# Five weight units loaded during attention, the mask product in one rounded pass, and the second gate rows six steps later

## The chip, the cores and the metric

The kernel runs as one program on the 8 cores of a Trainium2 chip. Each core computes 64 of the 512 tokens and reads nearly all weights for itself; nothing is exchanged between cores. The metric is the device time in microseconds (us) of the slowest core, as the median of repeated runs.

PE is the matrix engine, DVE the vector engine, ACT the scalar engine, POOL the GpSimd engine, and SP the engine that here only issues transfers. Each takes its own instructions in order, and they wait for each other on semaphores. 16 DMA engines per core move the data.

## The reference

One layer of a streaming encoder, float32, 512 tokens of width 2048. The first half of the layer mixes tokens through a recurrence (`y_rwkv`, 1024 columns) and a latent attention (`y_mla`, 8 heads of 128 columns); the second half is a gated MLP with a causal convolution of width 3.

```python
h = rms_norm(x, g_pre_mix) * (1 + scale_m) + shift_m
p = h @ w_in
o = concat([y_rwkv(p), y_mla(p)]) @ w_out          # w_out 2048 x 2048
x = x + gate_m * rms_norm(o, g_post_mix)
h = rms_norm(x, g_pre_ffn) * (1 + scale_f) + shift_f
u = h @ w_ffn_up                                    # 2048 x 11264
o = (gelu(gate(conv(u))) * val(conv(u))) @ w_ffn_down   # 5632 x 2048
x = x + gate_f * rms_norm(o, g_post_ffn)
```

Inside the attention a query sees the keys of its own and of earlier chunks of 64 tokens: `s = where(q_chunk >= k_chunk, s, -inf)` ahead of the softmax.

## The kernel before

The program has three stages, each closed by a barrier of all engines: `stage_mix` (norm, input projection and recurrence, to 694 us), `stage_attention` (to 785 us) and `stage_ffn` (the output projection `w_out`, then the MLP, to the end).

**The stream.** The weights of `stage_ffn` are 148 units of 1 MB: 16 of `w_out`, then 11 groups of 8 units of `w_up` and, one group behind, 4 units of `w_down`. They pass through 16 slots of 1 MB; unit n goes to slot n % 16 (`SLOT_OF`). `load_stream` (L1317) issues one on SP's queue and counts it on the slot's own semaphore; PE waits for that in `loaded(n)`. Slots 0 to 7 lie in the work area, and SP loads units 0 to 7 at the start of `stage_attention`. The other eight lie over tiles that the attention still uses: slots 8 to 11 over `z` (8 and 9 over the rows that the group norm of `y_rwkv` works in), 12 and 13 over the key and value up-projections `wk` and `wv`, 14 and 15 over the end of the area of `h`, where slot 14 covers part of the query up-projection `wq`. SP loads units 8 to 15 when `stage_ffn` begins. From unit 16 on it waits until PE has used unit n - 16:

```python
for n in range(EARLY_SLOTS, UNITS):
    if n >= SLOTS:
        sp.wait_ge(s["used"], n - SLOTS + 1)
    load_stream(sp, m, d, n)
```

**Attention.** PE makes the projections of keys (8 banks), queries (3) and values (8), counted in `proj`; ACT copies each bank out (`evac`, L1518). Beside them DVE norms `y_rwkv` in place in `z` (L1582 to L1589, five passes counted in `gn_scaled`). Then come 8 heads. `scores(h)` adds three products into one bank: `q`·`k` (L1466), the rotary part `qh`·`kr` (L1467) and the mask (L1469), where `early` (128x128, in the constants) times `late` (128x512, loaded into the last row of `z`) puts -1e30 on what a query may not see. DVE takes the row maximum (L1594), ACT the exponential (L1525), DVE divides (L1602), PE transposes (L1482), ACT copies the transposed weights (L1539), PE multiplies with the values (L1491). `scores(h + 2)` stands between the transposes of head h and its product with the values.

**Start of `stage_ffn`.** ACT issues five transfers of vectors (L1849 to L1853), the last `x_halo`. PE runs 16 steps k of the output projection, each with 4 products of 512 columns on the own tokens (L1709) and 4 on the two halo tokens (L1758). Behind step 2 it lays out the gate's rows in banks 4 to 6 (`mod_rows`, L1722, and `mod_rows_halo`, L1731). DVE multiplies them with the landed vectors (`gate_m`, L1933 and L1934). Behind step 6 PE waits for `gate_m` and lays out the second gate's rows in banks 4 and 5 (L1722 again). After step 15 come a norm, a residual and a turn of the tokens into columns, then the groups of the MLP: 8 steps `up`, and from the second group on 2 steps `down` of the group before, a turn, 2 more `down`.

Of the kernel before, what the change touches and what calls it, by code (L numbers as in the profile page):

```python
# [15 lines left out]
F32 = mybir.dt.float32  # L16
F32R = mybir.dt.float32r
I32 = mybir.dt.int32
ALU = mybir.AluOpType
ACT = mybir.ActivationFunctionType  # L20
# [3 lines left out]
P = 128  # L24
D = 2048
T = 512
# [26 lines left out]

SLOTS = 16
EARLY_SLOTS = 8
SUNIT = D
FGROUPS = FF // T
UPU = KD // 2
# [166 lines left out]
def con(m, name, n=None):  # L225

    at = CON[name]
    return m["con"][:, at:at + (n or P)]
# [1088 lines left out]
def load_stream(eng, m, d, n):  # L1317
    eng.dma_start(m["stream"][SLOT_OF(n)], stream_source(d, n)).then_inc(m["stream_loaded"][SLOT_OF(n)], 16)


def stage_attention(nc, mem, m, d):


    NT, NH = LATQ + LATKV + 1, 8
    names = ("squared", "sum", "root", "rstd", "lat", "tables", "swapped_k", "rot_k", "loaded_q", "loaded_k",
             "loaded_v", "masks", "proj", "evac", "swapped", "rot", "score", "max", "neg", "exp", "inv", "prob",
             "turned", "pt", "out", "y", "zeroed", "gn_mean", "gn_dev", "gn_sq", "gn_var", "gn_root", "gn_inv",
             "gn_scaled")

    with nc.cleanup_on_exit(), ExitStack() as ctx:  # L1330
        s = {n: nc.alloc_semaphore("at_" + n) for n in names}
        k, at = mem.put("at_k", [P, NH, T], F32, mem.h)
        v, at = mem.put("at_v", [P, T // P, NH * P], F32, at)
        wq, at = mem.put("at_wq", [P, LATQ, 12 * P], F32, at)
        q, at = mem.put("at_q", [P, NH, QB], F32, at)
        qh, at = mem.put("at_qh", [P, NH, QB], F32, at)
# [15 lines left out]
        y, gate, bonus = m["y_rwkv"], m["rwkv_gate"], m["rwkv_bonus"]  # L1352
        dev, dev_sq, gstd = (z[:, 2 * n:2 * n + 2, :].rearrange("p a n -> p (a n)")[:, 0:NPAIR * NT_OWN]
                             .rearrange("p (i t) -> p i t", t=NT_OWN) for n in range(3))
        small, _ = mem.put("at_small", [P, 2 * NH], F32, mem.work + EARLY_SLOTS * SUNIT * 4)
        nmax, den = small[:, 0:NH], small[:, NH:2 * NH]
        cos, sin = tables[:, 0, :], tables[:, 1, :]
        raw = z[:, 8:8 + NT, :]
# [30 lines left out]
        @blk.sync  # L1389
        def _(sp):  # L1390
            sp.dma_start(wk[:], d["w_k"]).then_inc(s["loaded_k"], 16)
            sp.dma_start(wq[:], d["w_q"]).then_inc(s["loaded_q"], 16)
            sp.dma_start(wv[:], d["w_v"]).then_inc(s["loaded_v"], 16)
            sp.dma_start(late, d["late"]).then_inc(s["masks"], 16)
            for n in range(EARLY_SLOTS):
                load_stream(sp, m, d, n)

            sp.wait_ge(s["masks"], 16)

        @blk.gpsimd  # L1400
# [3 lines left out]
        @blk.tensor  # L1404
        def _(pe):
            for n in range(2):
                pe.matmul(gn_bank(n), con(m, "heads"), y[:, GN[n], :], start=True, stop=True).then_inc(s["gn_mean"], 1)
            for t in range(NT - 1):
                pe.wait_ge(s["squared"], t + 1)
                n = t // LATQ  # L1410
                mm = pe.matmul(bank[n][:, span(n)], con(m, "ones"), sq[:, t, span(n)], start=t in (0, LATQ),
                               stop=t in (LATQ - 1, NT - 2))
                if t in (LATQ - 1, NT - 2):
                    mm.then_inc(s["sum"], 1)
            pe.matmul(bank[2][:], con(m, "swap"), raw[:, NT - 1, :], start=True, stop=True)\
              .then_inc(s["swapped_k"], 1)
            for n in range(2):
                pe.wait_ge(s["gn_sq"], n + 1)
                pe.matmul(gn_bank(n), con(m, "heads"), dev_sq[:, GN[n], :], start=True,
                          stop=True).then_inc(s["gn_var"], 1)  # L1420

            def banked(n):

                if n == 3:
                    pe.wait_ge(s["gn_root"], 2)
                if n >= 4:
                    pe.wait_ge(s["evac"], n - 3)
                return bank[PROJ[n % 4]]

            pe.wait_ge(s["loaded_k"], 16)  # L1430
            pe.wait_ge(s["lat"], LATKV)
            for h in range(NH):
                b = banked(h)
                for c in range(LATKV):
                    mm = pe.matmul(b[:], wk[:, c, h * P:(h + 1) * P], lat[:, LATQ + c, :], start=c == 0,
                                   stop=c == LATKV - 1)
                mm.then_inc(s["proj"], 1)

            pe.wait_ge(s["loaded_q"], 16)
            pe.wait_ge(s["lat"], LATQ + LATKV)  # L1440
            for n in range(3):
                b = banked(NH + n)
                for j in range(4):
                    w0 = (4 * n + j) * P
                    for c in range(LATQ):
                        mm = pe.matmul(b[:, j * P:(j + 1) * P], wq[:, c, w0:w0 + P], lat[:, c, OWN],
                                       start=c == 0, stop=c == LATQ - 1)
                mm.then_inc(s["proj"], 1)
            pe.wait_ge(s["loaded_v"], 16)
            for t in range(T // P):  # L1450
                for half in range(2):
                    b = banked(NH + 3 + 2 * t + half)
                    for c in range(LATKV):
                        mm = pe.matmul(b[:], lat[:, LATQ + c, t * P:(t + 1) * P], wv[:, c, half * T:(half + 1) * T],
                                       start=c == 0, stop=c == LATKV - 1)
                    mm.then_inc(s["proj"], 1)
                if t == 0:
                    pe.wait_ge(s["evac"], NH + 3)
                    pe.matmul(bank[6][:], con(m, "swap"), qr[:], start=True, stop=True).then_inc(s["swapped"], 1)

            def scores(h):
                b = bank[h % 3]
                if h >= 3:

                    pe.wait_ge(s["exp"], h - 2)
                pe.matmul(b[:], q[:, h, :], k[:, h, :], start=True, stop=False)  # L1466
                pe.matmul(b[:], qh[:, h, :], kr, start=False, stop=False)  # L1467

                pe.matmul(b[:], con(m, "early"), late, start=False, stop=True).then_inc(s["score"], 1)  # L1469

            pe.wait_ge(s["evac"], NPROJ)
            pe.wait_ge(s["rot"], 4)
            pe.wait_ge(s["rot_k"], 3)
            pe.wait_ge(s["masks"], 16)
            scores(0)
            scores(1)
            for h in range(NH):
                pe.wait_ge(s["prob"], h + 1)
                if h >= 2:
                    pe.wait_ge(s["pt"], h - 1)  # L1480
                for c in range(4):
                    mm = pe.transpose(pt_bank(h)[:, c * P:(c + 1) * P], pr[:, h % 2, c * P:(c + 1) * P],  # L1482
                                      con(m, "ident"))
                mm.then_inc(s["turned"], 1)
                if h + 2 < NH:
                    scores(h + 2)
                pe.wait_ge(s["pt"], h + 1)
                if h >= 2:
                    pe.wait_ge(s["y"], h - 1)
                for c in range(4):  # L1490
                    mm = pe.matmul(out_bank(h)[:, 0:QB], v[:, c, h * P:(h + 1) * P],  # L1491
                                   pt[:, h % 2, c * P:(c + 1) * P], start=c == 0, stop=c == 3)
                mm.then_inc(s["out"], 1)

        @blk.scalar
        def _(act):
# [31 lines left out]
            def keep_result(h):  # L1528
                act.wait_ge(s["out"], h + 1)
                act.activation(y_mla[:, h, :], out_bank(h)[:, OWN0 - Q0:QB], ACT.Copy).then_inc(s["y"], 1)  # L1530

            act.wait_ge(s["rot"], 4)
            exponents(0)
            exponents(1)
# [79 lines left out]
def stage_ffn(nc, mem, m, d, out):  # L1614
# [11 lines left out]
    with nc.cleanup_on_exit(), ExitStack() as ctx:  # L1626
# [59 lines left out]
        @blk.sync  # L1686
        def _(sp):
            for n in range(EARLY_SLOTS, UNITS):
                if n >= SLOTS:
                    sp.wait_ge(s["used"], n - SLOTS + 1)  # L1690
                load_stream(sp, m, d, n)
            for i in range(NB):
                sp.wait_ge(s["x2"], i + 1)
                for h in range(2):
                    sp.dma_start(out[:, cols(2 * i + h)], x1[HALF[h], cols(i)]).then_inc(m["stored"], 16)
            sp.wait_ge(m["stored"], 16 * QUADS)
# [7 lines left out]
        def _(pe):  # L1704
# [47 lines left out]
            for k in range(KD):  # L1752
                loaded(k)
                of_rows(k, y(k)[:, OWN], k == 0, k == KD - 1)
                if k == 0:
                    pe.wait_ge(s["yh"], 2)
                for j in range(QUADS):
                    mm = pe.matmul(bank[2][quad(j), :], yh[:, k, :], stream[SLOT_OF(k)][:, cols(j)], start=k == 0,  # L1758
                                   stop=k == KD - 1)
                mm.then_inc(s["used"], 1)  # L1760
                if k == 2:
                    mod_rows(2 * KD, 4)
                    mod_rows_halo(2 * KD, 6)
                if k == 6:
                    pe.wait_ge(s["gate_m"], NB + 1)
                    mod_rows(5 * KD, 4)
            total(TOTAL, 0, 2, "sq", "total")
# [347 lines left out]
```

## Time and profile before

| what | us |
|---|---|
| median of 3 runs (1241.23, 1241.32, 1246.84) | 1241.32 |
| the profiled execution, its device time | 1243.68 |
| its span on the slowest core (core 1), first to last instruction | 1241.9 |
| spans of the eight cores | 1229.2 to 1241.9 |
| PE busy on core 1 | 1095.0 (88%) |
| data moved by core 1's DMA engines | 312.44 MB, 252 GB/s over the span |

The profiled execution lies 2.4 us above the median, and 1.8 us of its device time lie outside the span. Starts are us from the first instruction of core 1. The granted clock of PE is 1.00 at its upper level (2.4 GHz) and 0.50 at its lower (1.2 GHz). A DMA share of 1.00 means that all 16 DMA engines moved data all the time. The profile gives a transfer as a chain piece from its issue to its landing, so a long piece is mostly the time in the queue.

### The profile page before, as it was taken

The numbers are of one execution on the slowest core, as the hardware profiler recorded it, in microseconds if no ns is written. First come the engines' busy times: TensorE is split into PE (matmuls) and PEld (weight loads), VectorE is DVE, ScalarE is ACT, GpSimd is POOL, SyncE is SP. The second block draws the span as 40 slices with busy tenths as digits, with TensorE's granted clock in tenths as the row PEclk, the third lists the DMA queues.
The fourth block names the chain that finished last, engine by engine and source line by source line (L and its number), as shares of the span: only waits on it lengthen the run. The fifth ranks groups of instructions, "written<-read, shape, count | busy, mean of one in ns | idle before, by whom it ended". The sixth has DMA issues, their size and how long they took to land. (4 is left out here: it accounts for less than half of the span.)

```text
span 1241.9 us, 24634 instructions; the slowest of 8 cores (1229.2 to 1241.9 us)
## 1 busy us (share of the span) xinstructions
PE 1095.0 (88%) x11046; PEld 609.4 (49%) x11046; DVE 554.3 (45%) x892; ACT 318.1 (26%) x622; POOL 133.0 (11%) x65
## 2 busy tenths in 40 slices
PE   4477778999998999999887799977999999998885
PEld 1233346767685777777665465323333333332231
DVE  6756654777876778787753323012111111111012
ACT  3211115334342434344232223002111111111002
POOL 0411002311211111211223000000000000000000
PEclk9788889999998999999986699987999999999999
DMA  9999966365745465655652580699999999999996
GB/s 296 310 319 338 341 212 186 115 202 171 249 178 188 163 210 192 214 207 186 221 173 100 177 289 1 200 346 342 330 343 343 324 345 339 335 342 337 340 340 220
DMA packets 47945, 312.44 MB, mean 252 GB/s; under 512 B 5344, under 2 KB 5344, under 8 KB 15584
## 3 DMA queue, kind: packets, MB, share of 16 engines
q1 hardware_dynamic: 46976, 308.24, 73.9%
q10 hardware_dynamic: 864, 2.62, 0.7%
q8 instruction: 87, 1.43, 0.4%
q14 instruction: 18, 0.15, 0.0%
HBM read 309.79 MB, written 1.05 MB: 250 GB/s over the span
## 5 line engine op out<-in xcount | busy, mean ns | idle before, releaser
L748 DVE CUSTOM_DVE_ANT_0 work<-work,vec 128x2048 f32<-128x2048 f32 x96 | 244.7, 2555 | 49.4 <-DMA work<-in_w_mod 49.4
L1994 DVE SCALAR_TENSOR_TENSOR ff_gate<-banks,vec,ff_gate 128x64 f32<-128x64 f32 x88 | 24.4, 277 | 320.3 <-ACT ff_val L1901 320.2
L534 POOL TENSOR_TENSOR w_lo<-w_raw,w_hi 128x1024 fp32r<-128x1024 f32 x42 | 105.7, 2520 | 437.0 <-ACT w_hi L554 437.0
L1069 PE MATMUL banks<-h_hi,w_hi 128*128 128x512 f32 x272 | 118.7, 436 | 3.5 <-DVE z L733 1.8
L1069 PE MATMUL banks<-h_hi,w_lo 128*128 128x512 f32 x272 | 117.4, 432 | 0.0
L1069 PE MATMUL banks<-h_lo,w_hi 128*128 128x512 f32 x272 | 111.3, 409 | 0.0
L1041 PE MATMUL banks<-piece,work 128*128 128x320 f32 x128 | 52.5, 569 | 47.0 <-DVE work L754 47.0
L1795 PE MATMUL banks<-work,ff_h 128*64 128x512 f32 x352 | 86.8, 614 | 2.7 <-DMA work<-in_w_up 2.1
L1890 ACT ACTIVATE ff_u<-banks 128x512 f32<-128x512 f32 x11 | 6.6, 597 | 252.8 <-PE banks L1802 252.8
L1041 PEld LDWEIGHTS banks<-piece,work 128*128 128x128 f32 x128 | 30.5, 248 | 71.6 <-DVE work L754 40.7
L1069 PEld LDWEIGHTS banks<-h_hi,w_hi 128*128 128x128 f32 x272 | 52.2, 192 | 17.4 <-issue 7.3
L1045 PE MATMUL banks<-work,piece 128*128 128x512 f32 x128 | 60.6, 617 | 0.0
L1069 PEld LDWEIGHTS banks<-h_lo,w_hi 128*128 128x128 f32 x272 | 52.2, 192 | 14.6 <-issue 3.9
L1069 PEld LDWEIGHTS banks<-h_hi,w_lo 128*128 128x128 f32 x272 | 52.1, 192 | 13.6 <-issue 1.6
L1709 PE MATMUL banks<-work,ff_hid 128*64 128x512 f32 x192 | 45.2, 601 | 6.8 <-DMA work<-in_w_down 5.5
L1795 PE MATMUL banks<-stream_z,ff_h 128*64 128x512 f32 x192 | 48.0, 621 | 2.9 <-DMA stream_z<-in_w_up 2.9
L554 ACT ACTIVATE w_hi<-w_raw 128x1024 fp32r<-128x1024 f32 x42 | 44.2, 1056 | 21.7 <-PE banks L1045 12.8
L922 DVE COPY_PREDICATED work<-con,banks 128x512 f32<-128x512 int32 x32 | 24.1, 752 | 53.7 <-PE banks L1012 53.7
L1802 PE MATMUL banks<-work,ff_h_halo 128*32 128x256 f32 x704 | 47.4, 387 | 0.0
L1795 PEld LDWEIGHTS banks<-work,ff_h 128*64 128x64 f32 x352 | 22.2, 138 | 47.7 <-issue 42.6
L563 ACT ACTIVATE work<-z,mod,gs 128x512 f32<-128x512 f32 x16 | 13.0, 814 | 118.8 <-DVE gs L874 114.6
L657 ACT ACTIVATE z<-banks 128x512 f32<-128x512 f32 x32 | 19.1, 598 | 93.9 <-PE banks L1012 93.9
(304 smaller groups left out, 1626.6 us busy)
## 6 DMA issues: line engine op xcount, KB each, us to landing
work<-in_w_mod SPq DMA_DIRECT2D x96, 1024.0 KB, 7.3
work<-in_w_up SPq DMA_DIRECT2D x44, 1024.0 KB, 32.2
stream_z<-in_w_up SPq DMA_DIRECT2D x24, 1024.0 KB, 28.1
work<-in_w_down SPq DMA_DIRECT2D x24, 1024.0 KB, 28.7
w_raw<-in_w_in SPq DMA_DIRECT2D x42, 512.0 KB, 5.7
piece<-in_pieces SPq DMA_DIRECT2D x16, 896.0 KB, 11.3
stream_late<-in_w_up SPq DMA_DIRECT2D x10, 1024.0 KB, 26.0
stream_spare<-in_w_up SPq DMA_DIRECT2D x10, 1024.0 KB, 26.4
```

The source lines that it names most:

```text
L534: pool.tensor_tensor(m["w_lo"][:, u % 2, :], m["w_raw"][:, u % 2, :], m["w_hi"][:, u % 2, :].bitcast(F32), ALU.subtract).then_inc(s["lo_re ...
L554: act.activation(m["w_hi"][:, u % 2, :], m["w_raw"][:, u % 2, :], ACT.Copy).then_inc(s["hi_ready"], 1)
L657: act.activation(by_head(X), of_heads(3, 4 * CH), ACT.Copy).then_inc(s["xe"], 1)
L748: dve.tensor_tensor_reduce(buf[:, u % MSLOTS, :], buf[:, u % MSLOTS, :], silu[:], 1.0, vec(m, "b_mod", c), ALU.mult, ALU.add, accum_out=m[ ...
L922: dve.copy_predicated(by_head(TQ[l]), int_masks(f"m{LEVELS[l]}"), of_heads(3, 0)).then_inc(s["t"], 1)
L1041: pe.matmul(bank[3 + j][:, 0:OCOLS], h[:, OWN], w[:, j * OCOLS:(j + 1) * OCOLS], start=n == 0, stop=n == KD - 1)
L1045: mm = pe.matmul(b[:], w[:, at_:at_ + P], h, start=n == 0, stop=n == KD - 1)
L1069: mm = pe.matmul((b_k if j < 2 else b_v)[:], w[:, u % 2, i * P:(i + 1) * P], h[:, k_, :], start=k_ == 0 and n % 3 == 0, stop=k_ == KD - 1 ...
L1709: mm = pe.matmul(bank[i][HALF[h], :], lhs, stream[SLOT_OF(n)][:, cols(2 * i + h)], start=first, stop=last)
L1795: pe.matmul(bank[b][HALF[h], :], h2[:, k, :], w[:, cols(2 * x + h)], start=k == 0, stop=k == KD - 1)
L1802: mm = pe.matmul(bank[b_halo][quad(j), 0:T // 2], h2_halo[:, k, :], w[:, at_:at_ + T // 2], start=k == 0, stop=k == KD - 1)
L1994: dve.scalar_tensor_tensor(out=tile[:, j, :], in0=tokens(j)[:, b, off:off + CH], scalar=conv(n, w + tap), in1=tile[:, j, :], op0=ALU.mult, ...
```

## The change

Three edits. (1) SP issues five units in `stage_attention` behind the first eight, each behind a wait: unit 12 after the last key projection, 14 after the last query projection, 8 and 9 after the last pass of the group norm, 13 after the last value projection. The loop of `stage_ffn` leaves them out. (2) ACT copies `late` and `early` into two new float32r tiles after the last copy of the projections; PE's mask product reads these, stands first of the three, and waits for the copies. (3) The second gate's rows are laid out behind step 12 in place of step 6.

```diff
+OVER_GN, OVER_WK, OVER_WV, OVER_WQ = (8, 9), 12, 13, 14
@@ stage_attention
+        late_r, at = mem.put("at_late", [P, T], F32R, at)
+        early_r, at = mem.put("at_early", [P, P], F32R, at)
@@ sync
             for n in range(EARLY_SLOTS):
                 load_stream(sp, m, d, n)
-
+            sp.wait_ge(s["proj"], NH)
+            load_stream(sp, m, d, OVER_WK)
+            sp.wait_ge(s["proj"], NH + 3)
+            load_stream(sp, m, d, OVER_WQ)
+            sp.wait_ge(s["gn_scaled"], 5)
+            for n in OVER_GN:
+                load_stream(sp, m, d, n)
+            sp.wait_ge(s["proj"], NPROJ)
+            load_stream(sp, m, d, OVER_WV)
             sp.wait_ge(s["masks"], 16)
@@ tensor, scores(h)
-                pe.matmul(b[:], q[:, h, :], k[:, h, :], start=True, stop=False)
-                pe.matmul(b[:], qh[:, h, :], kr, start=False, stop=False)
-
-                pe.matmul(b[:], con(m, "early"), late, start=False, stop=True).then_inc(s["score"], 1)
+                pe.matmul(b[:], early_r[:], late_r[:], start=True, stop=False)
+                pe.matmul(b[:], q[:, h, :], k[:, h, :], start=False, stop=False)
+                pe.matmul(b[:], qh[:, h, :], kr, start=False, stop=True).then_inc(s["score"], 1)
...
-            pe.wait_ge(s["masks"], 16)
+            pe.wait_ge(s["mask_kept"], 2)
@@ scalar, ahead of the heads
+            act.wait_ge(s["masks"], 16)
+            act.activation(late_r[:], late, ACT.Copy).then_inc(s["mask_kept"], 1)
+            act.activation(early_r[:], con(m, "early"), ACT.Copy).then_inc(s["mask_kept"], 1)
@@ stage_ffn, sync
             for n in range(EARLY_SLOTS, UNITS):
+                if n in (*OVER_GN, OVER_WK, OVER_WV, OVER_WQ):
+                    continue
@@ stage_ffn, tensor
-                if k == 6:
+                if k == 12:
                     pe.wait_ge(s["gate_m"], NB + 1)
                     mod_rows(5 * KD, 4)
```

The order of SP's transfers at the border of the two stages, before and then with the change (line numbers are one higher there; the two rows UNCONDITIONAL_BRANCH are the barrier; `stream_late` is the memory of slots 12 and 13, `stream_spare` of 14 and 15, `stream_z` of 8 to 11):

```order
122 L1318 DMA work<-in_w_out 128x2048 x8
123 L1330 UNCONDITIONAL_BRANCH
124 L1686 UNCONDITIONAL_BRANCH
125 L1318 DMA stream_z<-in_w_out 128x2048 x4
126 L1318 DMA stream_late<-in_w_out 128x2048 x2
127 L1318 DMA stream_spare<-in_w_out 128x2048 x2
128 L1318 DMA work<-in_w_up 128x2048 x8
```

```order
122 L1319 DMA work<-in_w_out 128x2048 x8
123 L1319 DMA stream_late<-in_w_out 128x2048
124 L1319 DMA stream_spare<-in_w_out 128x2048
125 L1319 DMA stream_z<-in_w_out 128x2048 x2
126 L1319 DMA stream_late<-in_w_out 128x2048
127 L1331 UNCONDITIONAL_BRANCH
128 L1700 UNCONDITIONAL_BRANCH
129 L1319 DMA stream_z<-in_w_out 128x2048 x2
130 L1319 DMA stream_spare<-in_w_out 128x2048
131 L1319 DMA work<-in_w_up 128x2048 x8
```

Five of the eight transfers behind the barrier now stand ahead of it; three (units 10, 11 and 15) are left.

On PE, around the second layout of gate rows in the output projection, before (L1709 and L1758 are a step's two rows, L1722 the layout) and then with the change (L1725, L1774 and L1738 are the same lines):

```order
1432 L1709 MATMUL banks<-work 64x512 x4
1433 L1758 MATMUL banks<-work,ff_yh 32x512 x4
1434 L1722 MATMUL banks<-con,mod 64x128 x16
1435 L1709 MATMUL banks<-work 64x512 x4
1436 L1758 MATMUL banks<-work,ff_yh 32x512 x4
1437 L1709 MATMUL banks<-stream_z,y_mla 64x512 x4
1438 L1758 MATMUL banks<-stream_z,ff_yh 32x512 x4
```

```order
1444 L1725 MATMUL banks<-stream_late,y_mla 64x512 x4
1445 L1774 MATMUL banks<-stream_late,ff_yh 32x512 x4
1446 L1738 MATMUL banks<-con,mod 64x128 x16
1447 L1725 MATMUL banks<-stream_late,y_mla 64x512 x4
1448 L1774 MATMUL banks<-stream_late,ff_yh 32x512 x4
1449 L1725 MATMUL banks<-stream_spare,y_mla 64x512 x4
1450 L1774 MATMUL banks<-stream_spare,ff_yh 32x512 x4
```

The layout, and the wait ahead of it, moved from behind step 6 (slot 6, in the work area) to behind step 12 (the first of the two slots of `stream_late`).

## Rows read from the trace of the kernel before

**Rows 1.** Busy time of core 1 by stretch; columns stand in the first line
```profile
core 1: us, PE busy (x) PEld busy (x) DVE busy (x) ACT busy (x) POOL busy (x), PEclk, DMA share, GB/s
670.60:697.80 27.20, 21.61 (x116) 13.35 (x117) 7.80 (x8) 6.50 (x18) 7.22 (x4) 0.50 0.10 29
748.50:785.10 36.60, 32.26 (x144) 19.77 (x144) 11.88 (x32) 12.68 (x33) 0.00 (x0) 1.00 0.00 1
...
889.00:1084.00 195.00, 195.00 (x1482) 69.06 (x1476) 23.01 (x106) 23.02 (x67) 0.00 (x0) 1.00 1.00 338
1084.00:1242.00 158.00, 133.14 (x952) 44.69 (x948) 17.66 (x73) 17.88 (x50) 0.00 (x0) 0.98 0.93 316
```

**Rows 2.** Chain that ended last: start, length, and what each piece is
```profile
788.29 24.28 DMA ff_x_halo<-in_x_halo
...
1200.39 30.39 DMA work<-in_w_down
```

**Rows 3.** Timeline of the attention: start, length, instruction, idle time before it
```profile
746.19 0.71 DVE L1589 TENSOR_TENSOR work<-z,work 128x528 f32<-128x528 f32 x1
...
747.88 0.60 ACT L1518 ACTIVATE at_v<-banks 128x512 f32<-128x512 f32 x1 [1.12 <-PE banks L1454]
...
748.53 1.12 PE L1466 MATMUL banks<-at_k,at_q 128*128 128x512 f32 x2 [0.69 <-ACT at_v L1518]
...
755.51 0.66 PE L1482 MATMUL banks<-con,at_pr 128*128 128x128 f32 x4 [1.56 <-DVE at_pr L1602]
...
763.82 1.02 PE L1466 MATMUL banks<-at_k,at_q 128*128 128x512 f32 x2
...
765.53 1.02 PE L1469 MATMUL banks<-z,con 128*128 128x512 f32 x2
...
766.39 1.05 PE L1491 MATMUL banks<-at_pt,at_v 128*128 128x128 f32 x8
...
767.72 1.02 PE L1466 MATMUL banks<-at_k,at_q 128*128 128x512 f32 x2
```

**Rows 4.** Timeline of PE in `stage_mix`: products of float32r tiles, 512 columns
```profile
598.59 0.50 PE L1069 MATMUL banks<-h_hi,w_lo 128*128 128x512 f32 x1
598.92 0.39 PE L1069 MATMUL banks<-h_hi,w_hi 128*128 128x512 f32 x1
```

**Rows 5.** ACT's groups by shape: count, busy us, mean ns, idle before
```profile
L569 ACT ACTIVATE h_hi<-work 128x512 fp32r<-128x512 f32 x16 | 9.8, 615 | 0.5 <-DVE work L754 0.5
...
L1500 ACT ACTIVATE at_sq<-z 128x128 f32<-128x128 f32 x4 | 0.9, 297 | 4.9 <-PEq L331 4.9
```

**Rows 6.** Timeline of PE in the output projection
```profile
793.76 1.97 PE L1722 MATMUL banks<-con,mod 128*64 128x128 f32 x32
...
802.40 1.94 PE L1709 MATMUL banks<-work 128*64 128x512 f32 x8
...
805.26 1.94 PE L1709 MATMUL banks<-work 128*64 128x512 f32 x8
...
814.54 3.30 PE L1722 MATMUL banks<-con,mod 128*64 128x128 f32 x32 [6.34 <-DVE ff_gate_m_halo L1934]
```

**Rows 7.** Timeline of SP: issues of the stream (merged, with its waits)
```profile
889.97 8.92 SPq L1318 DMA_DIRECT2D stream_z<-in_w_up  x4
```

**Rows 8.** Line L1318, the single issue at 890.0 us: issue to landing
```profile
DMA to landing us min/median/max: 8.7/8.7/8.7
```

**Rows 9.** Line L1318, the single issue at 911.9 us (unit 48)
```profile
DMA to landing us min/median/max: 11.0/11.0/11.0
```

**Rows 10.** Line L1318, the single issue at 785.1 us (unit 8), queue empty
```profile
DMA to landing us min/median/max: 8.2/8.2/8.2
```

**Rows 11.** Line L465, 96 loads of 1 MB in `stage_mix`
```profile
DMA to landing us min/median/max: 4.8/7.3/28.7
```

**Rows 12.** Stretches after the issue at 785.13 us: length, clock, DMA share, GB/s
```profile
786.10:787.10 1.00, 1.00 0.00 0
787.10:788.10 1.00, 1.00 0.66 139
```

More of the change, by code:

```diff
@@ L1327, in stage_attention @@
              "turned", "pt", "out", "y", "zeroed", "gn_mean", "gn_dev", "gn_sq", "gn_var", "gn_root", "gn_inv",
-             "gn_scaled")
+             "gn_scaled", "mask_kept")
     with nc.cleanup_on_exit(), ExitStack() as ctx:
@@ L1354, in stage_attention @@
                              .rearrange("p (i t) -> p i t", t=NT_OWN) for n in range(3))
-        small, _ = mem.put("at_small", [P, 2 * NH], F32, mem.work + EARLY_SLOTS * SUNIT * 4)
+        small, at = mem.put("at_small", [P, 2 * NH], F32, mem.work + EARLY_SLOTS * SUNIT * 4)
+        late_r, at = mem.put("at_late", [P, T], F32R, at)
+        early_r, at = mem.put("at_early", [P, P], F32R, at)
+        assert at <= m["persist"]
         nmax, den = small[:, 0:NH], small[:, NH:2 * NH]
```

## The prediction

> **What bounds the kernel now.** I read the busy time by stretch first. From 889 us on, the DMA share is 1.00 at 338 GB/s, and in the last 158 us PE is busy for 133 only, although its clock is 0.98 of full [rows 1]. So the weight stream, and not PE, sets the end. The chain of waits says the same: its last long piece is a `w_down` transfer that lands at 1200.39 + 30.39 = 1230.8 us, 11.1 us ahead of the end of the span, and only the last products and the final norm follow [rows 2]. One unit of 1 MB (1.0486 MB) takes 1.0486 / 338 GB/s = 3.10 us of the stream. What counts is therefore how early the stream starts, and that it never runs dry.
>
> Where does it run dry today? In the heads of the attention, 748.5 to 785.1 us, the DMA share is 0.00 [rows 1]: units 0 to 7 have landed, and units 8 to 15 are issued only behind the barrier, at 785.13. That is free room for 36.6 / 3.10, some eleven units.
>
> Two other places matter. In the heads PE sets the pace: from the first score product of one head to that of the next are 763.82 to 767.72, 3.90 us, and the rows in between follow each other without a wait [rows 3]. And in the output projection PE waits 6.34 us for `gate_m` [rows 6], which waits for the `x_halo` vector; that transfer takes 24.28 us from its issue, behind the stream's units [rows 2].
>
> **The five early units.** They remove 5 x 3.10 = 15.5 us of transfers from the stretch in which the stream is the bound, and put them where the share is 0.00. They are on time: the last two conditions, the group norm's last pass and the last value projection, are met at 746.9 and before 748.0 [rows 3]. From there five units need 15.5 us at most, with 37 us until the barrier. Behind SP's new waits stand only its other new issues and the barrier; nobody else waits for SP, so the waits cost nothing. If the cover were gone, the five would land in the stretch of today and the gain would be lost, no more.
>
> **The mask product.** A float32 score product takes half of 765.53 - 763.82, and the mask product 766.39 - 765.53: 0.86 us each [rows 3]. A float32r product of the same size takes 598.92 - 598.59 = 0.33 us as the first of its run [rows 4], which is its place here, between products of another type. That saves 0.53 per head; 0.86 is the most that can be saved. Six heads (2 to 7) are scored inside the loop that PE paces: 6 x 0.53 = 3.2 us. Against it stand two roundings on ACT: 0.62 us for 128x512 into float32r and 0.30 for 128x128 [rows 5]. They come after the last copy of the values, which ends at 748.48 and which PE waits for to begin [rows 3], so nothing hides them: scores(0) begins 0.9 us later and ends 0.9 - 0.53 = 0.4 later. The first transposes wait for the chain behind that score (1.56 us of wait, [rows 3]), so I let all of the 0.4 through. The sum A = 3.2 - 0.4 = 2.8 us by which the attention ends earlier. Its ends: -0.4, if the loop were paced by another engine, and 6 x 0.86 = 5.2.
>
> **The second gate rows.** From step 6 to step 12 PE has six more steps of 805.26 - 802.40 = 2.87 us in hand, 17.2 us against a wait of 6.34 [rows 6], and five units fewer stand in the queues beside the vectors. So the whole 6.34 goes. After that wait PE laid out the rows in 3.30 us; the same layout behind step 2, with PE busy ahead of it, took 1.97 [rows 6]. Without the wait I take the short one: B = 6.34 + 1.33 = 7.7 us by which the output projection ends earlier, 6.3 if the layout stays slow. What is late next is the norm behind step 15, which nothing here changes. DVE's second gate product now follows step 12 with three steps of PE to cover it.
>
> **Where the gain is given back.** The stream cannot run ahead of the slots: unit n needs PE to be done with unit n - 16. Today the queue is deep at the start of the MLP only because it starts late. The sharpest place is unit 40, released by the first unit of the second MLP group: it is issued at 889.97 [rows 7] and lands 8.7 us later, at 898.7 [rows 8]. Its release comes earlier by what PE gains, A + B = 10.5 us: at 879.5. Left to itself the stream would land it at 898.7 - 15.5 - 2.8 = 880.4, one us after its issue, which cannot be. So the stream is dry there, and the landing is the issue plus L, the time of a lone 1 MB transfer on an empty queue. After the issue at 785.13 no byte moved until about 787.4 (0.66 of the stretch from 787.1 is busy, [rows 12]): 2.3 us, and 3.10 for the bytes, so L = 5.4 us. The bounds are the shortest 1 MB load of the trace, 4.8 [rows 11], and unit 8 after the barrier, 8.2, which shared the engines with ACT's vectors [rows 10]. I take 5.4, since unit 40 has no such company. The Trainium skill, page "DMA: Bandwidth & Descriptors", section "Anatomy of one DMA", gives a fixed 2.0 us plus bytes at 436 GB/s, by which L would be an estimated 4.4 us and the gain 1 us larger; the shortest load here, 4.8 us, took longer than that.
>
> Unit 40 lands at 879.5 + 5.4 = 884.9 instead of 898.7: **13.8 us earlier**. From there on the stream holds that lead. At unit 48 the landing was 11.0 us behind the issue [rows 9], 5.6 more than L, and the stream gains on PE's releases only 13.8 - 10.5 = 3.3 us. Later the releases run ahead (2.87 us or less per unit against 3.10). At the end PE has 25 us of idle time in its last stretch [rows 1], about 11 of them in the closing norm, and the stream takes away 3.3 of the rest. So the stream stays the bound, and 13.8 us go through to the end.
>
> **The sum.** The span goes from 1241.9 to 1228.1 us, the profiled execution's 1243.68 to 1229.9. The median of the runs is 2.4 us below that execution, so I subtract from it: 1241.32 - 13.8 = 1227.5 us. If unit 40's release did not bind at all, the gain would be 15.5 + 2.8 = 18.3 (1223.0). With L at 8.2 and B at 6.3 it is 9.6 (1231.7); with A at -0.4 as well, 6.4 (1234.9).
>
> **Rivals.** *An engine instead of the stream.* If the heads turn out to be paced by the chain of ACT and DVE once PE is faster, A falls to -0.4 and the gain to 10.6: 1230.7 us. If PE sets the end, the gain is A + B = 10.5: 1230.8 us. Against the first speaks that PE needs 3.4 us per head even then; against the second its idle time at the end [rows 1].
>
> *The units are not early.* If SP's waits released late, or the five transfers finished no sooner, the stream would start with unit 8 as today, DMA share 1.00 to the end, and B would be hidden behind it: only A is left, 1238.5 us. Against it: the conditions are met at 746.9 and 748.0 [rows 3].
>
> *Slower: the clock in the heads.* PE now waits some 1.6 us ahead of scores(0), where it waited 0.69 [rows 3]. Should the granted clock fall to 0.50 there and stay for the whole stage, PE's 32.26 busy us [rows 1], less 8 x 0.53, would grow by 28 us, and the kernel would end at 1227.5 + 28 = 1255.5 us. This decides only if the low clock holds for 27.6 us, when the 13.8 us are used up. For it: a stretch of 27 us at 0.50 stands at the end of `stage_mix`, where PE was busy for 21.61 of 27.20 us [rows 1]. Against it: PE waited 1.56 us at 755.51 as well [rows 3], and the clock of the stretch is 1.00 [rows 1].
>
> **How the numbers follow.** Forecast with its own bounds 0.80; an engine as the bound 0.12; units not early 0.05; slower clock 0.03. A measurement of this kernel tells about 0.5% from no change, 6.2 us: faster means below 1235.1. The first two cases lie there but for the edge at 1234.9: faster 0.91. The third is "same", with that edge: 0.06. Slower: 0.03. The range reaches from just under the case without a dry stream, 1222, to 1233, which holds both engine rivals and all of the forecast but the sum of all low ends.
>
> **What would show it.** Right: the stretch of the heads moves some 5 MB where it moved none; the mask product takes 0.33 us or less, and a head some 3.4; no wait for `gate_m` and no `x_halo` in the chain; the output projection ends some 7.7 us sooner after the barrier; around the first two groups of the MLP the DMA share falls below 1.00 for some us, and the chain still ends in `w_down` transfers. Wrong: PE's last stretch without idle time (PE is the bound), a head still at 3.9 us, a granted clock of 0.50 in the heads, or a stream dry for longer than the 4.5 us that the sum gives back (18.3 - 13.8).

## The result and the profile after

The four runs give a median of 1233.85 us after 1242.66 us before. One of the four, 1324.05 us, was a slow run and is left out of the ratio; without it the median is 1232.26 us. The ratio is 0.9911 (0.9887 to 0.9936): 11.1 us faster, between 8.0 and 14.0. The forecast was 13.8 us, a ratio of 0.9889, and a range of 1222 to 1233 us, so the measurement lies near the range's upper end. In a second comparison, on another chip, the ratio was 0.9899 (0.9873 to 0.9924), with the forecast inside.

The profiled execution took 1235.43 us, with a span of 1233.6 on core 5, 8.3 us less than before. Its attention, though, begins at 696.9 us, and on core 1 before at 694.6: 2.3 us later, ahead of everything the change touches. From the start of the attention to the end it is 10.5 us shorter.

Busy time of core 5 by stretch, columns in the first line; heads, barrier, end of the output projection, MLP:

```profile
core 5: us, PE busy (x) PEld busy (x) DVE busy (x) ACT busy (x) POOL busy (x), PEclk, DMA share, GB/s
751.50:785.00 33.50, 28.80 (x136) 18.89 (x136) 11.94 (x32) 12.56 (x33) 0.01 (x1) 0.95 0.23 91
785.00:790.00 5.00, 4.97 (x18) 1.20 (x20) 0.85 (x5) 0.00 (x0) 0.98 (x2) 0.66 0.55 178
...
846.00:850.00 4.00, 4.00 (x35) 3.98 (x35) 0.38 (x2) 0.00 (x0) 0.00 (x0) 0.50 1.00 418
...
855.00:860.00 5.00, 5.00 (x42) 1.59 (x36) 0.00 (x0) 0.00 (x0) 0.00 (x0) 0.81 0.27 80
...
880.00:885.00 5.00, 5.00 (x44) 1.55 (x44) 3.68 (x17) 3.13 (x7) 0.00 (x0) 1.00 0.91 323
905.00:1084.00 179.00, 179.00 (x1344) 63.70 (x1340) 22.06 (x102) 21.73 (x64) 0.00 (x0) 1.00 1.00 339
1084.00:1233.00 149.00, 124.81 (x898) 43.03 (x896) 17.67 (x73) 17.88 (x50) 0.00 (x0) 0.99 0.92 315
```

Against [rows 1]: the heads take 33.5 us instead of 36.6 and move 91 GB/s instead of 1. That is 3.05 MB, three units; the other two were loaded earlier still. New is a hole: from 855 to 860 us the stream moves only 80 GB/s. Behind it the picture is that of before: share 1.00 at 339 GB/s, and 24 us of idle PE time in the last stretch. The stream is still the bound, and now it runs dry once.

SP's timeline (start, length, merged issues) shows why:

```profile
724.64 0.33 SPq L1319 DMA_DIRECT2D stream_late<-in_w_out  x1
735.36 0.33 SPq L1319 DMA_DIRECT2D stream_spare<-in_w_out  x1
749.01 0.80 SPq L1319 DMA_DIRECT2D stream_z<-in_w_out  x2
749.95 0.33 SPq L1319 DMA_DIRECT2D stream_late<-in_w_out  x1
...
834.41 3.19 SPq L1319 DMA_DIRECT2D stream_spare<-in_w_up  x2
856.74 9.05 SPq L1319 DMA_DIRECT2D work<-in_w_down  x4
...
882.74 8.93 SPq L1319 DMA_DIRECT2D stream_z<-in_w_up  x4
```

The row at 834.41 issues units 30 and 31, the last of the second round of slots. Unit 32 needs the slot of unit 16, the first of the MLP, which PE begins at 851.13; it is issued at 856.74. SP has nothing to issue for 19 us, and the queue runs empty: unit 31 lands at 853.3, unit 32 at 862.7, 9.5 us apart, where on core 1 before it was 2.9. The single issues at 856.7 and 882.7 us (units 32 and 40), from issue to landing, answer to [rows 8]:

```profile
DMA to landing us min/median/max: 6.0/6.0/6.0
...
DMA to landing us min/median/max: 6.4/6.4/6.4
```

Timelines of the attention and of PE (start, length, instruction, idle before it), against [rows 3, 6]:

```profile
749.96 0.60 ACT L1529 ACTIVATE at_v<-banks 128x512 f32<-128x512 f32 x1 [1.12 <-PE banks L1466]
750.45 0.62 ACT L1544 ACTIVATE at_late<-z 128x512 fp32r<-128x512 f32 x1
750.97 0.30 ACT L1545 ACTIVATE at_early<-con 128x128 fp32r<-128x128 f32 x1
...
751.42 0.47 PE L1478 MATMUL banks<-at_late,at_early 128*128 128x512 f32 x1 [1.50 <-ACT at_early L1545]
...
757.45 0.74 PE L1493 MATMUL banks<-con,at_pr 128*128 128x128 f32 x4 [1.90 <-DVE at_pr L1616]
...
758.42 1.91 PE L1479 MATMUL banks<-at_k,at_q 128*128 128x512 f32 x2
...
762.82 0.48 PE L1478 MATMUL banks<-at_late,at_early 128*128 128x512 f32 x1
763.13 1.02 PE L1479 MATMUL banks<-at_k,at_q 128*128 128x512 f32 x2
...
766.10 0.48 PE L1478 MATMUL banks<-at_late,at_early 128*128 128x512 f32 x1
...
826.80 1.97 PE L1738 MATMUL banks<-con,mod 128*64 128x128 f32 x32
...
851.13 3.68 PE L1811 MATMUL banks<-work,ff_h 128*64 128x512 f32 x8 [0.54 <-DVE ff_h L1998]
```

The mask product takes 763.13 - 762.82 = 0.31 us, and a head 766.10 - 762.82 = 3.28 us instead of 3.90. ACT's two roundings hold PE for 1.50 us, which then waits 1.90 for the first transposes. On this core the granted clock is 0.50 (1.2 GHz) from 757.9 to about 761: two score products at 758.42 take 1.91 us where two at 763.13 take 1.02. The second gate rows are laid out in 1.97 us, with no wait for `gate_m` ahead of them. The last row is PE's entry into the MLP.

The chain that ended last (start, length, piece), against [rows 2], holds no `x_halo` transfer any more and ends as before:

```profile
826.87 1.90 PE banks L1738 x32
...
1149.11 34.38 DMA work<-in_w_up
1191.21 31.25 DMA work<-in_w_down
```

### The profile page after: what moved, and what is told of

Read it like the earlier page. It is cut to its first block and busy times, and to the rows that moved or that the text cites. A ratio compares the mean times of both kernels' runs of the same rounds, so it can differ in the third digit from the quotient of the medians.

```text
span 1233.6 us, 24620 instructions; the slowest of 8 cores (1216.0 to 1233.6 us)
## 1 busy us (share of the span) xinstructions
PE 1084.0 (88%) x11038; PEld 605.9 (49%) x11038; DVE 554.5 (45%) x892; ACT 318.6 (26%) x624; POOL 131.2 (11%) x65
## 5 line engine op out<-in xcount | busy, mean ns | idle before, releaser
L1042 PE MATMUL banks<-piece,work 128*128 128x320 f32 x128 | 50.0, 547 | 51.8 <-DVE work L755 51.8
L1046 PE MATMUL banks<-work,piece 128*128 128x512 f32 x128 | 58.1, 596 | 0.0
L1725 PE MATMUL banks<-work,ff_hid 128*64 128x512 f32 x192 | 45.0, 601 | 7.5 <-DMA work<-in_w_down 7.3
```

What stands on the lines that cost most here:

```text
L1042: pe.matmul(bank[3 + j][:, 0:OCOLS], h[:, OWN], w[:, j * OCOLS:(j + 1) * OCOLS], start=n == 0, stop=n == KD - 1)
L1046: mm = pe.matmul(b[:], w[:, at_:at_ + P], h, start=n == 0, stop=n == KD - 1)
L1725: mm = pe.matmul(bank[i][HALF[h], :], lhs, stream[SLOT_OF(n)][:, cols(2 * i + h)], start=first, stop=last)
```

## The experiments

**The two theories.** *Releases* (theory 1 in the expectations): once five units are loaded early, the stream has more lead than it has slots, and the end follows the moment at which PE gives back the first slot of the MLP. *Bytes and rate* (theory 2): the end follows from how many units are left behind the barrier and how fast they flow, and what is missing from the 15.5 us was lost in transfers that flow more slowly.

The table has, of every profiled execution, the mean over eight cores (us), worked out from starts and landings in the trace: A, from the start of the attention to the first product of the output projection; B, from there to the first product of the MLP; their sum, the **release**; the gap between the landings of units 31 and 32; the landing of unit 40 and the end, both from the start of the attention. The part ahead of the attention, whose length varies by several us from one execution to the next, is thus left out. The ratio is that of the runs, to the kernel before on the same chip; runs with one letter shared a chip.

The table has one execution per kernel, and executions of one kernel lie several us apart (e0: 1235.5 to 1239.9), so one or two us in its end decide nothing. The traces of before and after come from the first comparison, the others from the chips a, b and c, on which the kernel before took 1249.9 to 1252.0 us (medians) and not 1242.7. Part of this is the stream: in e1 it has the same bytes behind the barrier as in before, and a deep queue as well, but takes 446.9 us from the barrier to the landing of its last unit, where before took 444.2. Units 48 to 147 land 3.11 us apart in before and after, and 3.12 to 3.15 in the twelve other traces. Beside those the end of before therefore looks too early, by some 2 to 4 us (an estimate: 99 units at 0.02 to 0.04 us).

```
kernel            A     B   release  gap  unit 40   end    ratio (95%)
before          90.5  70.5  161.0    3.0   202.5   545.8   1
after           87.7  65.7  153.4    8.8   191.4   536.0   0.9911 (0.9887-0.9936)
e0_change       86.9  64.7  151.6    8.8   189.8   536.4   0.9899 (0.9873-0.9924) a
e1_loads_late   87.4  65.1  152.5    3.3   199.9   545.5   0.9964 (0.9946-0.9982) a
e2_mask_f32     90.8  64.5  155.2    7.5   194.0   542.4   0.9914 (0.9890-0.9939) a
e3_step6        86.8  70.4  157.2   13.6   195.6   541.8   0.9940 (0.9917-0.9962) a
e4_unit10       87.1  64.9  152.0   11.0   190.2   538.5   0.9893 (0.9851-0.9935) b
e5_delay        87.2  69.8  157.0   12.6   195.3   544.7   0.9924 (0.9891-0.9956) b
e7_warm         87.3  63.4  150.7    5.4   188.1   537.2   0.9873 (0.9833-0.9914) b
e8_slot17       86.9  64.7  151.6    2.6   186.4   534.2   0.9857 (0.9817-0.9898) b
e9_rows_in_norm 87.0  63.3  150.3    6.4   188.3   536.5   0.9881 (0.9850-0.9911) c
e10_slot17_rows 87.5  63.5  151.0    2.9   184.4   533.6   0.9893 (0.9855-0.9932) c
e11_all         86.6  62.7  149.3    3.1   183.7   533.4   0.9849 (0.9831-0.9868) c
e12_loads_alone 90.7  70.0  160.7   13.0   198.9   545.5   0.9971 (0.9951-0.9991) c
```

**The change again**, as measure for the others.

> The changed kernel once more, as the common base for the runs beside it. Both theories: some 11 us below the kernel before (ratio 0.991). Theory 1 (releases): with the five units loaded early the stream is dry for about 6 us ahead of unit 32 and is then paced by what PE releases, so the end follows PE's steps and not the bytes. Theory 2 (bytes and rate): the end follows the number of units left behind the barrier and the rate of the DMA engines, and the dry stretch is made up later. Here both expect the DMA share below 1.00 around 850 to 860 us and 1.00 from about 900 us on.

Measured: 1238.72 us against 1249.91. The gap ahead of unit 32 is there again, 8.8 us.

**The releases without the loads**: SP's waits and loads in the attention are taken out, the mask product and step 12 stay.

```
-            sp.wait_ge(s["proj"], NH)
-            load_stream(sp, m, d, OVER_WK)
 ... (and the four other units)
-                if n in (*OVER_GN, OVER_WK, OVER_WV, OVER_WQ):
-                    continue
```

> The five units are loaded behind the barrier again; the rounded mask product and the layout behind step 12 stay. Theories 1 and 2 both: the stream starts as in the kernel before, with a deep queue, so the output projection's gain is hidden behind it and only the attention's 2.4 us or so are left (ratio 0.998). A third theory, that PE's earlier end of the output projection pays by itself: 8 to 9 us (0.993).

Measured: the release comes 8.5 us earlier than before, the end 0.3 us in the profile and 4.5 us by the runs (0.9964), which shuts out the third theory's 0.993. The stretch in which the other runs have their hole (core 3, columns as above):

```profile
850.00:855.00 5.00, 4.97 (x24) 1.45 (x24) 1.65 (x7) 2.01 (x7) 0.00 (x0) 0.50 1.01 351
```

Share 1.01, and units 31 and 32 land 3.3 us apart (mean over the cores): the stream does not wait for a slot, and the output projection's gain has nothing to act on. What is left is the attention's 3.1 us, by which the barrier and the stream start earlier; in the profile the slower flow of this chip hides most of it.

**The loads without the releases**: the mask product of before, as the last of the three and with no roundings on ACT, and the layout behind step 6; only the five loads remain.

```
-                pe.matmul(b[:], early_r[:], late_r[:], start=True, stop=False)
+                pe.matmul(b[:], con(m, "early"), late, start=False, stop=True).then_inc(s["score"], 1)
 ... (its place and its wait as before, and no roundings on ACT)
-                if k == 12:
+                if k == 6:
```

> The five early units alone: mask product in float32, second gate rows behind step 6, as in the kernel before. Theory 1: PE's steps and so the releases stay as they were but for a shorter wait for the vectors, and the stream waits for them: 0 to 3 us below the kernel before (ratio 0.9975 to 1.000). Theory 2: five units less behind the barrier, 15 us (0.988).

Measured: the end is 0.3 us earlier, though five units went over early. Where they went (core 6; PE enters the MLP at 862.6):

```profile
857.60:862.60 5.00, 4.46 (x38) 4.28 (x38) 0.89 (x4) 0.51 (x2) 0.00 (x0) 0.50 0.00 0
862.60:867.60 5.00, 5.00 (x24) 1.40 (x24) 1.60 (x7) 1.97 (x7) 0.00 (x0) 0.50 0.00 0
867.60:872.60 5.00, 5.00 (x40) 1.48 (x32) 0.00 (x0) 0.00 (x0) 0.00 (x0) 0.92 0.69 223
```

Ten microseconds in which nothing moves. In the table the loads alone save 0.3 us, the releases alone 0.3 and both together 9.4 (e0), but these three compare traces of different chips. The runs, each against before on its own chip, say 3.6 us (0.9971), 4.5 (0.9964) and 12.6 (0.9899). On one chip the loads beside the earlier releases are worth 6.8 us (1238.72 against 1245.49 us, e0 and e1), and alone 3.6, between 1.1 and 6.1; this points to more together than the two added up; how much more stays open. The 15 us of bytes and rate (0.988) lie far outside e12's interval.

**Step 12 undone** (`k == 12` to `k == 6`), and **the mask product undone** (as in the run above):

> The second gate rows behind step 6 again, the early units and the rounded mask product stay. Theory 1: PE waits for the vectors again, the release of units 32 and 40 falls back by as much as PE waits (some 3 to 6 us, less than before since fewer units stand beside the vectors) and the end with it (ratio 0.994 to 0.996). Theory 2: the bytes are the same, so nothing is lost (0.991).

> The mask product in float32 again, last of the three and without ACT's two roundings; the early units and the layout behind step 12 stay. Both theories: the barrier comes 2.4 to 2.8 us later than in the change and all of it goes through to the end (ratio about 0.993). If ACT's roundings and a lower clock in the heads ate the saving on the slow cores, under 1 us is lost (0.991 to 0.992).

Measured, step 6: PE waits for `gate_m` again (timeline of PE, core 4), the stream stands (the stretch ahead of the MLP), the release is 5.6 us later than in e0 and the end 5.5; by the runs 4.3 (1243.00 against 1238.72 us).

```profile
812.69 3.30 PE L1738 MATMUL banks<-con,mod 128*64 128x128 f32 x32 [6.85 <-DVE ff_gate_m_halo L1950]
```

```profile
855.50:860.50 5.00, 4.97 (x26) 1.43 (x26) 1.65 (x7) 2.01 (x7) 0.00 (x0) 0.57 0.00 0
```

Mask product: the release is 3.7 us later, and the end 6.0 in the profile, part of it from two cores alone (from the barrier to the end 455.3 and 456.5 us on cores 4 and 5, at most 452.1 on the six others, with B the same 64.5 on all). The runs, 1240.16 against 1238.72 us, don't tell it from e0; its price in the runs stays open.

Without the loads, then, a release of 161.0 and one of 152.5 give nearly the same end (545.8, 545.5, on two chips). With them, 160.7, 157.2, 155.2 and 151.6 give 545.5, 541.8, 542.4 and 536.4: 9.1 us of release for 9.1 us of end. Within one execution, on one chip, the same shows. In e12 PE's wait for the vectors lets B run from 64.9 to 74.0 us over the eight cores, and the time from the barrier to the end follows with 0.77 us per us (correlation 0.92); in e3, from 65.2 to 73.3 us, with 0.84 (0.83). A core with slow transfers could be late in both, which e5, below, excludes as the whole cause. That the end follows the release is the theory of releases; that it follows one for one is not shown, and the runs give somewhat less.

**Fewer bytes behind the barrier**: a sixth unit, number 10, is loaded early.

```
-OVER_GN, OVER_WK, OVER_WV, OVER_WQ = (8, 9), 12, 13, 14
+OVER_GN, OVER_WK, OVER_WV, OVER_WQ, OVER_QLAT = (8, 9), 12, 13, 14, 10
 ... (the loop of `stage_ffn` leaves it out, too)
             load_stream(sp, m, d, OVER_WQ)
+            load_stream(sp, m, d, OVER_QLAT)
```

> The change with a sixth early unit: unit 10, whose slot lies over the query latents, is loaded after the last query projection. Theory 1 (releases): the stream reaches the end of its free slots 3 us sooner and waits there 3 us longer, so nothing is gained (ratio as the change, 0.990; at most 0.5 us). Theory 2 (bytes and rate): one unit less behind the barrier, 3.1 us (0.9875).

Measured: unit 31 lands 2.2 us earlier than in e0 (64.8 against 67.0 us behind the barrier), unit 32 at 75.8 as in e0. The hole is longer by what was saved (core 5), and the end is not earlier in the profile. The runs alone could not tell here, since the interval of 0.9893 holds both forecasts; bytes and rate falls with e12 and e3, and with this trace.

```profile
847.90:852.90 5.00, 4.98 (x24) 1.44 (x24) 1.64 (x7) 2.00 (x7) 0.00 (x0) 0.50 0.00 2
```

**A later release**: eight squares of `x1_halo` on ACT, used by nothing, each with its own wait, in the norm between the output projection and the MLP.

```
+            act.wait_ge(s["sq2_halo"], 1)
+            for n in range(8):
+                act.activation(squares[:, 2, :], x1_halo[:], ACT.Square).then_inc(s["delay"], 1)
+                act.wait_ge(s["delay"], n + 1)
```

> The change with eight more squares of 128x512 on ACT, each waiting for the one before, ahead of the second root of the norm, so that PE begins the MLP 5 to 6 us later; their results are not used. Theory 1: units 32 and 40 are released that much later and the end moves by the same 5 to 6 us (ratio 0.994 to 0.995). Theory 2: the stream sets the end and PE has idle time there, so the end does not move (0.990).

Measured: B grows by 5.1 us, against e0 the landing of unit 40 moves by 5.6 and the end by 8.3; against e4, on the same chip, the end moves by 6.2. The runs, 1243.06 against 1240.03 us for e4, say 3.0. That the end moves with the release is plain; by how much stays open, with 3 us in the runs and more than the release in the profile.

**A warm clock**: seven products into an idle bank, used by nothing, placed in the same norm.

```
+            warm(2)
             total(TOTAL, ...)
+            warm(4)
             total(TOTAL2, ...)
+            warm(1)
```

> The change with seven more float32 products of 128x512 on PE in the waits of the norm, into a bank that is free there; their results are not used. They are meant to keep the granted clock at 1.00 where it is 0.50 from the norm to the first MLP steps. Theory 1: the turn of the tokens and the first step take half as long, units 32 and 40 are released 3 to 4.5 us earlier, and the end moves by it (0.9865 to 0.9875). Theory 2: no gain (0.990). If the products hold PE up instead, the MLP begins later and the end with it.

Measured: on two cores the clock stayed at 1.00 into the MLP. Core 2, ahead of and behind its start at 840.3 us:

```profile
840.00:845.00 5.00, 4.63 (x32) 1.48 (x32) 1.99 (x8) 2.35 (x8) 0.00 (x0) 1.00 1.01 403
```

On the two, B is 61.9 us, and the barrier to the end takes 445.7 and 446.3. On the three cores whose B is 64.6 or 64.7 it is 452.5 to 453.4. That is 7 us of end for 2.7 of release, more than the theory gives, and in e2 cores with one and the same B lie as far apart, so these cores prove nothing by themselves. The mean over the cores is no better than e0's (537.2), and the runs don't separate the two.

**A seventeenth slot**, behind the eight of the work area (`y_rwkv` goes to the end of the persistent tiles, clear of it), so that unit n waits for unit n - 17, and unit 32 for the last of the output projection.

```
-SLOTS = 16
+SLOTS = 17
-        for name in ("y_rwkv", "rwkv_gate", "rwkv_bonus"):
+        for name in ("rwkv_gate", "rwkv_bonus", "y_rwkv"):
 ...
+        last, _ = mem.put("stream_last", [P, SUNIT], F32, mem.work + EARLY_SLOTS * SUNIT * 4)
+        m["stream"].append(last)
```

> The change with a seventeenth slot in memory that is free behind the attention (the results of the attention are stored in another order for it), so that unit n waits for unit n - 17. Theory 1: unit 33 takes the place of unit 32 at the release, and the end comes one unit, about 3 us, earlier (0.9875). Theory 2: bytes and rate are as before, no gain (0.990).

Measured: the gap ahead of unit 32 is gone, 2.6 us. Core 6, from the start of the MLP (849.9) on:

```profile
849.90:854.90 5.00, 4.95 (x24) 1.45 (x24) 1.67 (x7) 2.04 (x7) 0.00 (x0) 0.50 1.00 419
854.90:859.90 5.00, 5.00 (x40) 1.39 (x32) 0.00 (x0) 0.00 (x0) 0.00 (x0) 1.00 0.93 297
859.90:864.90 5.00, 5.00 (x48) 1.81 (x48) 0.00 (x0) 0.00 (x0) 0.00 (x0) 1.00 0.90 292
```

Unit 40 lands 3.3 us earlier than in e0, the end comes 2.2 earlier. The hole is not gone but smaller, and it has moved behind unit 32: units 32 and 33 land 4.9 us apart (mean over the cores), and shares of 0.93 and 0.90 stand there.

**The second gate rows inside the norm**, alone, with the seventeenth slot, and with both and three products that keep PE busy around the first scores (used by nothing).

```
-                if k == 12:
-                    pe.wait_ge(s["gate_m"], NB + 1)
-                    mod_rows(5 * KD, 4)
 ... (behind the first total of the norm:)
+            pe.wait_ge(s["gate_m"], NB + 1)
+            mod_rows(5 * KD, 4)
 ... (DVE's product with these rows, and PE's wait for it, move behind the norm)
 ... (the third run, around the first scores:)
+            warm(1)
             pe.wait_ge(s["mask_kept"], 2)
             scores(0)
             scores(1)
+            warm(2)
```

> The change with the second gate rows laid out in PE's wait between the two sums of the norm (and DVE's product with them behind the norm), instead of behind step 12. Theory 1 (releases): the output projection ends 2 us earlier, and where the layout keeps the clock at 1.00 the turn is faster too; the end moves by 2 to 3.5 us against the change (ratio 0.987 to 0.988). Theory 2 (bytes and rate): no gain (0.990).

> The seventeenth slot and the gate rows in the norm together. Theory 1: the two add up, 4 to 7 us below the change (ratio 0.984 to 0.987), the lowest so far. If the stream is no longer dry with the slot alone, the rows add nothing (as the slot alone, 0.986).

> As the run with slot and rows, and three more float32 products on PE while it waits ahead of the first and behind the second score (into a bank that is free; results not used). If PE's waits there let the granted clock fall to 0.50 in the heads or in the first steps of the output projection on some cores, these cores now keep 1.00 and their attention takes as long as on the others, 1.6 us less (ratio as slot and rows, or up to 1.5 us lower). If the clock falls for another reason, no difference.

Measured: the rows alone shorten B by 1.4 us and the end not at all (536.5); the runs (0.9881) don't tell them from e0. With the slot the end is at 533.6, with the products at 533.4, both 0.6 to 0.8 us from the slot alone, too little to tell. By the runs slot and rows together (0.9893) are not the lowest so far and miss both forecasts, 0.984 to 0.987 and the slot's 0.986; the interval of 0.9855 to 0.9932 still holds most of these. The runs of e11 are the fastest of all, 1232.53 against 1251.99 us; the interval of its ratio lies wholly below that of e0. It is the best version found, 1.5% faster than before, but not told apart from the slot alone (0.9817 to 0.9898). With its products PE waits 0.18 us ahead of the first transposes instead of 1.90, and the heads run at full clock (PE's timeline and the heads' stretch of core 2):

```profile
755.76 0.66 PE L1501 MATMUL banks<-con,at_pr 128*128 128x128 f32 x4 [0.18 <-DVE at_pr L1624]
```

```profile
749.80:781.60 31.80, 28.84 (x141) 18.88 (x139) 11.95 (x32) 12.57 (x33) 0.00 (x0) 1.00 0.24 96
```

## Why the prediction was right, and where its sizes were off

- **What bounds the kernel**: right. The chain still ends in a `w_down` transfer, the share is 1.00 again from 905 us on, and PE keeps its idle time at the end.
- **Five units early, 15.5 us, capped by the slots**: right, and the step that carried the forecast. e12 shows the cap at its hardest: with PE's releases as before, 3.6 of the 15.5 us are left in the runs, and next to nothing in the profile. The forecast put the gain at the release, and e3, e5 and e12 put it there.
- **The place of the hole**: half right. Unit 40 was called the sharpest place; most of the dry time lies eight units ahead, before unit 32. From barrier to landing, unit 40 still gained the less of the two (9.4 us against 10.0 from core 1 to core 5), so the sum was made at the tighter one.
- **A**, forecast 2.8: 90.6 on core 1 before, 88.2 on core 5 after, so 2.4; 2.8 as a mean over the cores, 3.6 in e0. The head gains 0.62 us, not 0.53, and the roundings cost what was said. On the cores where the clock fell, five of the eight, 1.7 us went back. That the mean is the forecast's 2.8 is luck: the two misses cancel.
- **B**, forecast 7.7: 72.2 to 66.1, so 6.1. On the two cores with no low clock right behind the barrier B is 64.5, 7.7 less; the others lose 1.6 us to it in the first step of the output projection (0.66 in the stretch 785 to 790). And 72.2 was one core: the mean of before is 70.5, so the mean gain in e0 is 5.9.
- **L**, forecast 5.4: 6.4 at unit 40, 6.0 at unit 32. The 4.4 us that the prediction works out beside it from the Trainium skill, page "DMA: Bandwidth & Descriptors", section "Anatomy of one DMA", lie further off; the page gives that fit for transfers that GpSimd issues, and SP issues these. Part of B came back before unit 40: its release, 104.8 us behind the barrier before ([rows 7], 889.97 - 785.13), is at 97.7 now, 7.1 earlier, so 0.6 are missing there. These three terms were mis-sized: 0.4 + 0.6 + 1.0 less, and unit 40 lands 11.8 us earlier (measured from the start of the attention) instead of 13.8.
- **"From there on the stream holds that lead"**: wrong by 1.3 us, and the step that failed. Units 40 to 48 land 3.25 us apart instead of 3.03 on these two cores, and from 11.8 the gain falls to the 10.5 at the end. Why these eight flow more slowly stays open. That the queue is short there does not explain it: in e1, where unit 40 lands 16 us after its issue, they land 3.18 us apart, in e0, on the same chip, where it lands after less than 7, 3.21.
- **The rivals**: the engine as the bound did not come, nor units that are late. The number alone would not tell: both engine rivals forecast 10.5 or 10.6 us, and the trace has 10.5. The rows decide: a head went from 3.90 to 3.28 us, and PE has 24 us of idle time at the end. The clock in the heads did come, on some cores and for 3.4 us instead of a whole stage, at 1.7 us instead of 28.
- **The signs listed ahead**: the heads moved 3 MB, not 5, since two units were over before they began; the head (3.28), the wait and the chain came as said. Two of the signs of being wrong came as well, in part: a granted clock of 0.50 in the heads, for 3.4 us, and a stream dry for longer than 4.5 us, since the 9.5 us between units 31 and 32 alone are 6.4 more than a unit takes (3.1).

## What to carry to other kernels

Once a prefetch into a ring of slots has filled the ring, it is worth only as much as the consumer gives slots back sooner: cost it at the first unit that has to wait for a slot, as release plus the time of a lone transfer, and not by the bytes that were moved ahead. Two edits can each be worth little alone and more together, here 0.3% and 0.4% against 1.0%, so an edit that measures as useless should be tried again beside the one that moves the other side of the same wait. Compare traces of one chip: across chips the table made 0.3 us of what the runs have as some 4. Take a wait's price from the mean over the cores as well as from the slowest, since B ran from 66.3 to 73.4 us between them here, in before.

## What the hardware showed that was not expected

- **The clock fell on some cores only.** With the same waits of 1.50 and 1.90 us, the heads took 31.8 us on three cores of the profiled execution and 33.5 on five. Over the ten profiled executions with the rounded mask product and none of e11's products it was 24 cores of 80; with those products 0 of 8, which is too few to show that they did it.
- **A stream can flow faster than its steady rate.** Core 5 moved 418 GB/s from 846 to 850 us, core 2 of e7 403, core 6 of e8 419, against 339 in the long stretch. The Trainium skill, page "HBM Reference", section "Specifications (TRN2)", says that a core that streams alone reaches about 425 GB/s, and about 358 when both cores of a pair stream; the rates fit, with the neighbour dry at that time. The traces of two cores have no common zero of time, so this is argued and not shown.
- **A lone transfer of 1 MB on an empty queue** took 6.0 and 6.4 us here (units 32 and 40 of core 5). While units were issued one by one as slots came free they landed 3.39 us apart in e0 (units 32 to 40, mean over the cores), against 3.16 with a deep queue in e1 on the same chip; PE gave their slots back every 3.2 us.
